# Prompt attention: scores, maximum and exponential by key head, and the expert dots ahead of a copy

### What is the reference?

```python
ATTN_HEADS = 16; KV_HEADS = 2; ATTN_HEAD_DIM = 64; ATTN_SCALE = 64 ** -0.5; SEQ = 512

def _masked_softmax(s, mask):
    s = jnp.where(mask, s.astype(jnp.float32), -jnp.inf)
    m = jnp.max(s, axis=-1, keepdims=True)
    ...
    p = jnp.exp(s - m)
    return p / jnp.maximum(jnp.sum(p, axis=-1, keepdims=True), 1e-30)

def _sel_attend(q, rows, pos, q_pos):
    s = jnp.einsum('btgjd,btgsd->btgjs', q, rows[..., 0, :]).astype(jnp.float32) * ATTN_SCALE
    mask = (pos <= q_pos[None, :, None, None])[:, :, :, None, :]
    p = _masked_softmax(s, mask)
    return jnp.einsum('btgjs,btgsd->btgjd', p.astype(rows.dtype), rows[..., 1, :])

# o = gates[..., 0:1] * o_cmp + gates[..., 1:2] * o_sel + gates[..., 2:3] * o_win
# PEER, beside it on the same engines: act = gelu(h . peer_u[experts]), y = sum of (g * act) * peer_v[experts]
```

### What does the change do?

The score matmul and the mask matmul are issued side by side, each side with its own signal; the wait for the exponentials of the step before is by side; the maximum is taken in two instructions, each after its side's signal; each exponential waits for its own maximum. On VectorE the hook with the expert dots (`ex.dve`) moves from behind the copy to directly behind the maxima.

```diff
--- before.py
+++ after.py
@@ -1426,16 +1426,14 @@
                 t, br, j = duos[d]
                 kT = k.ksT if br == 1 else k.kwT
                 n = width(d)
-                if d:
-                    pe.wait_ge(exped, 2 * d)
                 for side in range(KVH):
                     part = slice(HD * side, HD * side + HD)
+                    if d:
+                        pe.wait_ge(exped, 2 * d + side - 1)
                     mm(k.ps[:, side, 0:n], k.qT[part, j, P * (t - t0):P * (t - t0) + P], kT[part, 0:n], start=True,
                        stop=False, skip_group_check=True)
-                for side in range(KVH):
-                    last = mm(k.ps[:, side, n - P:n], k.identb[:], k.causal[:], start=False, stop=True,
-                              skip_group_check=True)
-                last.then_inc(scored, 1)
+                    mm(k.ps[:, side, n - P:n], k.identb[:], k.causal[:], start=False, stop=True,
+                       skip_group_check=True).then_inc(scored, 1)
 
             def turn(d):
                 for side in range(KVH):
@@ -1489,8 +1487,8 @@
                     if g.first:
                         pages.act(i)
                     n = width(i)
-                    act.wait_ge(maxed, i + 1)
                     for u in (2 * i, 2 * i + 1):
+                        act.wait_ge(maxed, u + 1)
                         if u >= 4:
                             act.wait_ge(turned, u - 3)
                         nc.scalar.activation(weights(u)[:, 0:n], k.ps[:, u % 2, 0:n], ACT.Exp, bias=nmax[:, u:u + 1],
@@ -1514,9 +1512,10 @@
             own = Link(dve, own_s)
 
             def top(d):
-                dve.wait_ge(scored, d + 1)
-                v.tensor_reduce(nmax[:, 2 * d:2 * d + 2], k.ps[:, 0:2, 0:width(d)], AX.X, ALU.max,
-                                negate=True).then_inc(maxed, 1)
+                for u in (2 * d, 2 * d + 1):
+                    dve.wait_ge(scored, u + 1)
+                    v.tensor_reduce(nmax[:, u:u + 1], k.ps[:, u % 2, 0:width(d)], AX.X, ALU.max,
+                                    negate=True).then_inc(maxed, 1)
 
             def give(d):
                 t, br, j = duos[d]
@@ -1535,6 +1534,7 @@
             for i in range(N + 1):
                 if i < N:
                     top(i)
+                    ex.dve(i)
                 if i:
                     dve.wait_ge(turned, 2 * i)
                     if i - 1 >= 4:
@@ -1543,7 +1543,6 @@
                 if i >= 6 and (i - 6) % 4 == 0:
                     add((i - 6) // 4)
                 if i < N:
-                    ex.dve(i)
                     if g.first:
                         pages.dve(i)
                     give(i)
```

### Where does the old version spend its time?

One profiled execution on the slowest core, in us unless ns is written; L12 is line 12 of the kernel. 1 busy time (PEld: TensorE's weight loads), 2 busy tenths in 40 slices (PEclk: granted clock), 3 DMA queues, 4 the chain that ended last, 5 costly groups with the idle time before them and its releaser, 6 DMA issues. The chain is left out here.

```text
span 2839.9 us, 31459 instructions
## 1 busy us (share of the span) xinstructions
PE 2071.8 (73%) x10991; PEld 1318.8 (46%) x10991; DVE 1487.8 (52%) x3552; ACT 619.3 (22%) x1824; POOL 1480.3 (52%) x1509
## 2 busy tenths in 40 slices
PE   8999988987967879967889956754257676646044
PEld 6788863765645557633355533332144443111010
DVE  4421024136998975337731468768676666105910
ACT  4331027023423220015520112321011110000000
POOL 1210000016445576747654678767757777566775
PEclk9999989988977989989999977776678998868577
DMA  5224353445863899989989979989989999999998
GB/s 183 96 75 139 131 196 131 156 144 189 292 232 104 295 366 413 356 333 366 339 322 380 367 242 354 410 315 349 404 301 397 411 411 370 389 403 400 385 409 325
DMA packets 209781, 843.32 MB, mean 297 GB/s; under 512 B 25753, under 2 KB 32729, under 8 KB 190105
## 3 DMA queue, kind: packets, MB, share of 16 engines
q0 software_dynamic: 170912, 644.95, 60.1%
q1 hardware_dynamic: 38712, 196.36, 18.8%
HBM read 821.80 MB, written 23.54 MB: 298 GB/s over the span
## 5 line engine op out<-in xcount | busy, mean ns | idle before, releaser
L3419 POOL DMA_INDIRECT e_ring<-in_peer_u,e_idx x576 | 655.4, 1138 | 379.6 <-DVE e_dot L3575 203.5
L3419 POOL DMA_INDIRECT e_ring<-in_peer_v,e_idxT x576 | 610.0, 1059 | 315.2 <-issue 155.6
L3575 DVE CUSTOM_DVE_ANT_0 e_ring<-e_ring,e_h 128x1024 f32<-128x1024 f32 x576 | 705.3, 1260 | 105.6 <-DMA e_ring<-in_peer_u,e_idx 41.7
L3486 PE MATMUL ps<-e_ring,e_wz 128*32 128x512 f32 x2304 | 357.1, 749 | 339.1 <-DMA e_ring<-in_peer_v,e_idxT 336.0
L3486 PEld LDWEIGHTS ps<-e_ring,e_wz 128*32 128x32 f32 x2304 | 75.8, 126 | 539.8 <-issue 532.5
L362 PE MATMUL ps<-hT_ahead,wb 128*128 128x320 f32 x384 | 111.0, 444 | 0.3 <-DMA wb<-in_weights 0.3
L1685 POOL CAST ra_atf<-ra_at 128x32 f32<-128x32 uint32 x8 | 1.7, 211 | 174.1 <-DVE ra_hit L1678 174.1
L362 PEld LDWEIGHTS ps<-hT_ahead,wb 128*128 128x128 f32 x384 | 73.0, 195 | 29.6 <-issue 3.1
L3618 DVE TENSOR_TENSOR e_x<-e_x,ps 128x512 f32<-128x512 f32 x10 | 6.4, 684 | 152.7 <-PE ps L3486 152.7
L1084 POOL MEMSET inda<- 128x256 f32 x1 | 0.3, 311 | 150.7 <-POOLq L3870 150.7
L641 POOL TENSOR_TENSOR sa_xdt<-xnata,dt 128x512 f32<-128x512 f32 x8 | 8.3, 1042 | 112.5 <-ACT hT_ahead L504 97.9
(11 more groups left out here) (728 smaller groups left out, 4296.1 us busy)
## 6 DMA issues: line engine op xcount, KB each, us to landing
wb<-in_weights SPq DMA_DIRECT2D x63, 1024.0 KB, 6.1
e_ring<-in_weights SPq DMA_DIRECT2D x36, 1024.0 KB, 4.8
wb<-in_late_weights SPq DMA_DIRECT2D x6, 2048.0 KB, 10.5
room<-in_late_weights SPq DMA_DIRECT2D x6, 2048.0 KB, 14.8
h<-in_weights SPq DMA_DIRECT2D x11, 1024.0 KB, 8.0
xs<-in_weights SPq DMA_DIRECT2D x10, 1024.0 KB, 7.9
e_ring<-in_peer_u,e_idx POOLq DMA_INDIRECT x576, 7.4
e_ring<-in_peer_v,e_idxT POOLq DMA_INDIRECT x576, 9.2
```

The lines of the kernel that those rows point to most:

```text
L3419: nc.gpsimd.indirect_dma_start(out=self.ring[:, self.slot(place), :], out_offset=None, in_=k.peer_u if kind == "u" else k.peer_v, in_offse ...
L3486: last = nc.tensor.matmul(k.ps[32 * b:32 * b + 32, self.SUMS + i, :], self.wz[:, at:at + 32], self.ring[:, self.slot(self.v_at[n]), 512 * ...
L3575: v.tensor_tensor_reduce(uu, uu, self.h[:, tile % 2, :], 1.0, 0.0, ALU.mult, ALU.add, self.dot[:, tile % 2, t:t + 1]).then_inc(self.dotted, 1)
```

### How long did it take before?

| | |
|---|---|
| median of 3 runs | 2853.25 us (2848.94 to 2860.22) |
| the profiled execution's own time, and its span | 2841.58 us, 2839.9 us |
| TensorE matmul busy in the span | 2071.8 us (73%) |
| VectorE | 1487.8 us (52%) |
| ScalarE | 619.3 us (22%) |
| GpSimd | 1480.3 us (52%) |
| bytes moved, mean rate | 843.32 MB, 297 GB/s |

### What was predicted before the run?

It took a ring of waits between engines, none full, to bound the prompt attention stage, with TensorE the second run's limit afterwards. Sum: 2853 less 15, plus 2 given back, 2840 us, range 2820 to 2858.

### Faster or slower?

Run time stayed within half a per cent, up by 0.45%.

The changed kernel takes 2865.33 us (median of 42 runs, 2847.5 to 2880.26) against 2851.8 us before (42 runs beside them, 2837.79 to 2863.87). The ratio is 1.0045, with a 95% interval of 1.0032 to 1.0057: slower by 0.45%, some 13 us. The profiled execution has a span of 2856.6 us, 16.7 us above the one before.

The account below looks back on a forecast made before the run.

Parts of the forecast that it names:

- The lost overlap: On TensorE, mask matmuls between the sides' scores end their overlap: 0.2 to 0.4 us a step, 12 and 5 us.
- A score that is ready sooner: Prompt attention, second run: scores by side start before the second exponential ends, against VectorE's 25.9 us wait for scores.
- Two maxima in place of one: On VectorE, the maxima cover the same columns in two instructions, costing under 0.1 us more a step.
- The waits ahead of VectorE's copy: Second run: dots placed ahead of VectorE's copy fill its 11.3 plus 9.2 us of waits for the transposes.
- TensorE as the new limit of the second run: Second run: 147 us of TensorE work, 4.6 us a step, becomes its limit; about 5.0 us a step, 13 us saved.
- The side on which it could end slower: TensorE's lost overlap, 17 us, falls whole on the path, waits move to transposes: about 2870 us; chance of slower 0.08.
- Gathers that can't keep up: Prompt attention: DMA is already at 0.90 of the stretch, so gathers can take back some of the saving, 2 us.

### Why was the prediction wrong?

It said 2840 us, 13 us under the 2853.25 us that it started from; 2865.33 us was measured, 13.5 us more than the 2851.8 us of the kernel before beside it. By its steps:

- **The main cause, as measured.** The change put a mask matmul, which uses all 128 rows of the array, between the scores of the two key heads, which use 64 rows each and until then ran at the same time. The score matmuls' busy time went from 20.17 and 34.04 us in the two runs of the stage to 41.40 and 68.33 us, and the stage runs from 95.1 and 177.4 us to 102.9 and 184.3 us. With the old order put back alone, and all the rest of the change kept, the kernel took 2826.69 us, ratio 0.9896 to the kernel before; with the new order alone put into the kernel before, it took 2907.19 us, ratio 1.0192.
- **The lost overlap was foreseen, and mis-sized. This is the step that failed.** The prediction put it at 0.2 to 0.4 us a step, 12 us in the second run of the stage and 5 us in the first. TensorE's busy time rose by 31.5 and 19.6 us. It priced the two matmuls that would no longer be hidden at 0.41 ns a column, which is how the four grew with their width while they overlapped, 0.3 us a step at 384 columns. A run with both heads' scores on the same half of the rows shows 0.32 us for each matmul of 384 columns (0.83 ns a column), so 0.64 us lost a step. The prediction put the second turn from score to mask at nothing, and it takes another 0.36 us. That makes 1.00 us a step at 384 columns, 1.20 us at 512 (2.27 us from first score to last mask, against 1.07 before) and 0.56 us at 128 (0.99 against 0.43). The Trainium skill, TensorE: Matmul & The Clock Gate, section Why this matters for your kernels, says that matmuls with few rows, each in a row group of its own, run concurrently, and that a single one with 32 rows takes as long as one with 128. The trace agrees with the first: 0.85 us for four matmuls of 64 rows on two halves, 0.84 us for two on one. No run here shows the second.
- **The clock, which the prediction left as it was.** In the first run of the stage TensorE's mean granted clock went from 0.93 to 0.88: it stood at the lower of its two levels (1.2 and 2.4 GHz) for 23.9 us in place of 13.7. Two score matmuls of 128 columns took 0.48 us at the upper level and 0.79 us at the lower. By these figures the clock is 4 to 5 us (an estimate) of the 19.6 us more that TensorE was busy there, and up to as much of the 7.8 us that this run lost. In the second run the clock was the same (41.0 and 41.4 us at the lower level), and so was its mean over the whole execution (0.855 and 0.854). Even at one clock TensorE gained some 15 us of work in the first run, against the 5 us foreseen.
- **A score that is ready sooner.** The prediction expected the signal by side to let the next score start before the second exponential is over. It does: in a step of the second run it starts 0.04 us before that exponential begins. But one side alone takes 0.91 us where both together took 0.92 us, so the first maximum starts 1.10 us after the score in place of 1.17 us, and the second at 2.10 us. Parting the matmuls made nothing ready sooner, as the two were one piece of time. The signals and waits by side did gain where the order of the matmuls was left alone: the first run of the stage, which has no dots, took 89.5 us with them and 95.2 us without.
- **Two maxima in place of one.** They were to cost under 0.1 us a step. VectorE's busy time rose by 4.5 us in the first run, 0.14 us a step, and by 2.4 us in the second, 0.08 us a step. VectorE isn't the limit in either.
- **The waits ahead of VectorE's copy.** This was right. They fell from 22.6 to 2.1 us. With the dots moved alone they fell to 2.5 us, but the wait for scores grew by 13.6 us, and the second run of the stage went from 177.4 to 171.7 us (the whole kernel's 0.9974, interval 0.9946 to 1.0001, doesn't clear its noise).
- **TensorE as the new limit of the second run, near 5.0 us a step.** The mechanism was right and the size was not: it is busy 170.05 of 184.30 us, 5.76 us a step. The first run was to save 2 us, with TensorE busy 85 of 93 us; TensorE fills 101.13 of 102.90 us, and the run lost 7.8 us.
- **The side on which it could end slower.** The prediction gave about 2870 us for the case that a lost overlap of 17 us falls whole on the path while the waits only move to TensorE's transposes. The time came within 5 us of that, but not by that sum, so the closeness is luck. TensorE's busy time grew by 51.1 us, not 17; 36.4 us of it went into time in which TensorE had been idle (13.6 and 38.9 us before, 1.8 and 14.3 us after), and 14.7 us made the stage longer. VectorE's waits moved to the scores (45.2 to 70.0 us), not to the transposes.
- **Gathers that can't keep up.** 2 us were set aside for it. TensorE waited 1.5 us for gathered rows in the second run.

What stays open: with the scores together and the rest kept, the two stage runs are 13.0 us shorter than before and the profiled span 11.1 us, but the medians differ by 27.5 us (interval 20 to 40). The profiled execution of the kernel before, 2841.58 us, is among the faster of its runs, and that of this kernel, 2830.49 us, is 3.8 us above the median of its four, which can account for the difference; no further trace shows it. How much of the 0.9896 is due to the split maxima and signals, and how much to the dots, wasn't run apart beyond the dots alone; by the stage runs, one trace of each kernel, the split added 5.7 us in the first (95.2 with the dots alone, 89.5 with both) and 1.7 us in the second (171.7 and 170.0). Why the clock fell for longer isn't shown either.

### What carries over to other kernels?

Before parting two matmuls to signal one of them sooner, look whether they overlap: if four take as long in the timeline as two, they are one piece of time. Here a full-height matmul between them doubled it. Signals can be split without touching the order of the matmuls, and here that took the kernel from 1.0045 to 0.9896 of the time before. To price an overlap, take the time of one side alone, not the growth of the overlapped pair (here 0.83 against 0.41 ns a column), and add the turns to the instruction that parts them.

### What was not expected of the hardware?

- Two fp32 score matmuls (each two instructions in the trace) on different halves of the rows overlap wholly, though the program issues them one behind the other: 0.85 us for both, 0.84 us for one alone (384 columns).
- Going from the 64-row score to the 128-row mask and back once more costs 0.36 us a step, beside 0.64 us for the lost overlap at 384 columns and some 0.22 us at 128. From the start of a bf16 mask matmul to the next fp32 instruction it is 0.16 us if that is a 64-row score and 0.06 us if it is a 128-row transpose, so the change of height goes with 0.10 us, the change of type back to fp32 with none. The Trainium skill, TensorEngine Tiling (Array Packing), section Key Properties, says that a change of tiling mode drains TensorE. The 0.10 us are in line with that; no run here tells a drain from the ordinary emptying of the array.
- The lower clock went along with the lost overlap. In the first run of the stage the clock stood at the lower level for 23.9 us in the changed kernel, 34.1 us with the mask between the scores alone and 27.3 us with both heads on one half, but for 13.7, 13.7 and 10.2 us in the three kernels that kept the overlap (before, dots moved alone, scores together with the rest of the change). Ahead of the 23.9 us TensorE was busy for 26.83 of 27.60 us at the upper level. These are single traces. Over whole executions the mean clock was 0.847 with the mask between the scores alone (mean of 4 runs) against 0.853 in the kernel before (13 runs). No run shows why the clock fell.
- A wait between the two sides parts them as well: with the signals by side and the masks behind both scores it took 1.47 us in place of 0.92 us in a step where the second side had to wait for its exponential.
